# The end of a two-block transformer: last pair in halves, token sums on TensorE, table load moved

## The diff under test

The sums of the first three pairs come before the last pair's residual add. The last pair is added in two halves; VectorE, no longer ScalarE, scales its halves; ScalarE squares them one by one. The two last additions of squares are gone: TensorE sums over the channels four slots of squares in eight matmuls into one bank, in between the turns. A square root of one column is placed ahead in ScalarE's program. The first row piece is cut in two, and there are five stores instead of four. In an earlier norm two semaphores are merged into one.

```diff
@@ -2599,12 +2599,12 @@
             after.squares(act, 3)
             st.split_hi(act, N + 1, 0)
         else:
+            after.load_root(act)
             after.hi(act, 1)
             after.squares(act, 1)
+            after.squares(act, 2)
             after.hi(act, 2)
-            after.squares(act, 2)
-            after.squares(act, 3)
-            after.hi(act, 3)
+            after.squares_last(act)
             after.root(act, banks[4])
             after.rows_act(act, banks)
 
@@ -2732,17 +2732,23 @@
         if layer == 0:
             st.split_lo(dve, N, 1)
             after.lo(dve, 2)
-        after.x_add(dve, 3, banks[7])
-        after.square_sum(dve, 1)
         if layer == 0:
+            after.x_add(dve, 3, banks[7])
+            after.square_sum(dve, 1)
             after.lo(dve, 3)
-        after.square_sum(dve, 2)
-        after.square_sum(dve, 3)
-        if layer == 0:
+            after.square_sum(dve, 2)
+            after.square_sum(dve, 3)
             st.split_lo(dve, N + 1, 0)
         else:
+            after.square_sum(dve, 1)
+            after.square_sum(dve, 2)
+            after.x_add_last(dve, banks[7])
+            after.hi_last(dve)
             after.inverse(dve)
             after.rows_dve(dve, banks)
+
+
+ROW_PIECES = ((0, 0, 256), (0, 256, 512), (1, 0, 512))
 
 
 class FinalNorm(Norm):
@@ -2758,19 +2764,60 @@
                                              bias=self.K.cst("zero"), scale=self.gain[:, k:k + 1])
         last.then_inc(self.K.sem("scaled"), 1)
 
+    def load_root(self, act):
+
+        self.nc.scalar.activation(self.K.RSALL[:, 0:1], self.K.cst("one"), ACT.Sqrt, bias=self.K.cst("zero"))
+
+    def x_add_last(self, dve, bank):
+        self.wait_out(dve, 3)
+        for j in range(2):
+            x = self.K.X[:, 6 + j, :]
+            self.nc.vector.tensor_tensor(x, x, bank[:, j * T:(j + 1) * T], ALU.add).then_inc(self.K.sem("x_new"), 1)
+
+    def hi_last(self, dve):
+        for j in range(2):
+            k = 6 + j
+            dve.wait_ge(self.K.sem("x_new"), 4 * self.n + j)
+            self.nc.vector.tensor_scalar(self.scaled[:, k * T:(k + 1) * T], self.K.X[:, k, :], self.gain[:, k:k + 1],
+                                         None, ALU.mult).then_inc(self.K.sem("scaled_last"), 1)
+
+    def squares_last(self, act):
+        act.wait_ge(self.K.sem("square_sum"), 4 * self.n + 1)
+        for j in range(2):
+            act.wait_ge(self.K.sem("x_new"), 4 * self.n + j)
+            self.nc.scalar.activation(self.K.SQ[:, 1, j * T:(j + 1) * T], self.K.X[:, 6 + j, :], ACT.Square,
+                                      bias=self.K.cst("zero")).then_inc(self.K.sem("squares"), 1)
+
+    def turn_tile(self, pe, banks, k):
+        for t in range(NT):
+            last = self.nc.tensor.transpose(banks[2 * t + k // 4][:, (k % 4) * P:(k % 4 + 1) * P],
+                                            self.scaled[:, k * T + t * P:k * T + (t + 1) * P], self.K.cst("ident"))
+        return last
+
+    def token_sums(self, pe, bank, slot, j, first=False, final=False):
+
+        for t in range(NT):
+            last = self.nc.tensor.matmul(bank[:, t:t + 1], self.K.SQ[:, slot, j * T + t * P:j * T + (t + 1) * P],
+                                         self.K.cst("ones")[:, 0:1], start=(first and t == 0),
+                                         stop=(final and t == NT - 1))
+        return last
+
     def turn(self, pe, banks):
-        for p in range(4):
+        for p in range(3):
             pe.wait_ge(self.K.sem("scaled"), p + 1)
-            for k in (2 * p, 2 * p + 1):
-                for t in range(NT):
-                    last = self.nc.tensor.transpose(banks[2 * t + k // 4][:, (k % 4) * P:(k % 4 + 1) * P],
-                                                    self.scaled[:, k * T + t * P:k * T + (t + 1) * P], self.K.cst("ident"))
-        last.then_inc(self.K.sem("out_turned"), 1)
-        pe.wait_ge(self.K.sem("square_sum"), 4 * self.n + 4)
-        for t in range(NT):
-            last = self.nc.tensor.matmul(banks[4][:, t:t + 1], self.K.SQ[:, 2, t * P:(t + 1) * P],
-                                         self.K.cst("ones")[:, 0:1], start=True, stop=True)
-        last.then_inc(self.K.sem("rms_sum"), 1)
+            self.turn_tile(pe, banks, 2 * p)
+            self.turn_tile(pe, banks, 2 * p + 1)
+        pe.wait_ge(self.K.sem("square_sum"), 4 * self.n + 2)
+        self.token_sums(pe, banks[4], 0, 0, first=True)
+        self.token_sums(pe, banks[4], 0, 1)
+        pe.wait_ge(self.K.sem("squares"), 4 * self.n + 4)
+        self.token_sums(pe, banks[4], 1, 0)
+        pe.wait_ge(self.K.sem("scaled_last"), 1)
+        self.turn_tile(pe, banks, 6)
+        pe.wait_ge(self.K.sem("squares"), 4 * self.n + 5)
+        self.token_sums(pe, banks[4], 1, 1, final=True).then_inc(self.K.sem("rms_sum"), 1)
+        pe.wait_ge(self.K.sem("scaled_last"), 2)
+        self.turn_tile(pe, banks, 7).then_inc(self.K.sem("out_turned"), 1)
 
     def root(self, act, bank):
         act.wait_ge(self.K.sem("rms_sum"), self.n + 1)
@@ -2788,8 +2835,8 @@
     def rows_act(self, act, banks):
         self.wait_rs(act)
         act.wait_ge(self.K.sem("out_turned"), 1)
-        for h in range(2):
-            self.nc.scalar.activation(self.out_tile(0, h), banks[h][:, :], ACT.Copy,
+        for h, a, b in ROW_PIECES:
+            self.nc.scalar.activation(self.out_tile(0, h)[:, a:b], banks[h][:, a:b], ACT.Copy,
                                       scale=self.K.RS[:, 0:1]).then_inc(self.K.sem("rows0"), 1)
 
     def rows_dve(self, dve, banks):
@@ -2799,12 +2846,14 @@
                                          ALU.mult).then_inc(self.K.sem("rows1"), 1)
 
     def store(self, sp, out):
-        for h in range(2):
-            for t in range(NT):
-                sp.wait_ge(self.K.sem(f"rows{t}"), h + 1)
-                sp.dma_start(out[0, t * P:(t + 1) * P, h * 512:(h + 1) * 512],
-                             self.out_tile(t, h)).then_inc(self.K.sem("stored"), 16)
-        sp.wait_ge(self.K.sem("stored"), 16 * 2 * NT)
+        for x, (h, a, b) in enumerate(ROW_PIECES):
+            sp.wait_ge(self.K.sem("rows0"), x + 1)
+            sp.dma_start(out[0, 0:P, h * 512 + a:h * 512 + b],
+                         self.out_tile(0, h)[:, a:b]).then_inc(self.K.sem("stored"), 16)
+            if x < 2:
+                sp.wait_ge(self.K.sem("rows1"), x + 1)
+                sp.dma_start(out[0, P:2 * P, x * 512:(x + 1) * 512], self.out_tile(1, x)).then_inc(self.K.sem("stored"), 16)
+        sp.wait_ge(self.K.sem("stored"), 16 * (len(ROW_PIECES) + 2))
 
 
 def program(nc, io, out):
```

More of the change, by code:

```diff
@@ L472, in scaled_mean @@
     def scaled_mean(self, dve, bank):
-        RS, step = self.K.RSALL, self.K.sem("scaled_mean")
+        RS, step = self.K.RSALL, self.K.sem("norm_steps")
         dve.wait_ge(self.K.sem("scaled_rms_sum"), 1)
@@ L479, in second_root @@
     def second_root(self, act):
-        act.wait_ge(self.K.sem("scaled_mean"), 2)
+        act.wait_ge(self.K.sem("norm_steps"), 2)
         self.nc.scalar.activation(self.K.RSALL[:, :], self.K.RSALL[:, :], ACT.Sqrt, scale=1.0 / D,
@@ L484, in second_inverse @@
     def second_inverse(self, dve):
-        RS, step = self.K.RSALL, self.K.sem("second_rs")
+        RS, step = self.K.RSALL, self.K.sem("norm_steps")
         dve.wait_ge(self.K.sem("second_rms"), 1)
         self.nc.vector.reciprocal(RS[:, :], RS[:, :]).then_inc(step, 1)
-        dve.wait_ge(step, 1)
+        dve.wait_ge(step, 3)
         self.nc.vector.tensor_tensor(RS[:, :], RS[:, :], self.R1[:, :], ALU.mult).then_inc(self.K.sem("rs"), 1)
```

## What the kernel has to compute

```python
def rms_norm_2(x, g):
    xf = x.astype(jnp.float32)
    y = xf * lax.rsqrt(jnp.mean(xf * xf, axis=-1, keepdims=True) + NORM_EPS)
    return (y * g.astype(jnp.float32)).astype(x.dtype)

def second_block(x, mem, norm_g, w_in, mem_norm_g, w_mem_kv, w_out, final_norm_g):
    ...
        mixed = jnp.concatenate([o_sb, o_mb, o_mem], axis=-1)
        x = x + jnp.einsum('btc,cd->btd', mixed, w_out[layer])
    return rms_norm_2(x, final_norm_g)
```

## Baseline

| | |
|---|---|
| time, median of 3 runs (lowest to highest) | 946.13 us (945.95 to 946.43) |
| the profiled execution's own time | 944.86 us |
| its span | 943.1 us |
| TensorE matmul busy | 923.0 us, 98% |
| VectorE busy | 680.2 us, 72% |
| ScalarE busy | 555.3 us, 59% |
| HBM read, written | 147.26 MB, 1.05 MB |

### Its profile

The page is one execution under the profiler, slowest core; times in us unless marked ns, Lnnn a source line. Parts: engine busy times, 40 slices in busy tenths (PEclk is TensorE's granted clock), DMA queues, the critical chain, the costliest instruction groups (busy, mean ns, idle before and its releaser), DMA issues.

```text
span 943.1 us, 20419 instructions
## 1 busy us (share of the span) xinstructions
PE 923.0 (98%) x8864; PEld 872.0 (92%) x8864; DVE 680.2 (72%) x972; ACT 555.3 (59%) x851; POOL 7.6 (1%) x12
## 2 busy tenths in 40 slices
PE   8899999999999999999999999999999999999996
PEld 7888789999999999878999999999989899989896
DVE  6898667766664589966677667448789679688675
ACT  6873466644443488446655445338587667585665
POOL 0010000000000001000000000000000000000000
PEclk9999999999999999999999999999999999999998
DMA  9442015575555544211366655554444335444231
GB/s 323 160 166 85 5 49 218 196 261 197 184 204 194 180 149 149 107 47 47 135 230 247 224 200 203 181 199 158 150 164 134 115 133 185 157 172 149 98 134 68
DMA packets 23145, 149.89 MB, mean 159 GB/s; under 512 B 2576, under 2 KB 2832, under 8 KB 6032
## 3 DMA queue, kind: packets, MB, share of 16 engines
q1 hardware_dynamic: 23056, 148.59, 44.1%
HBM read 147.26 MB, written 1.05 MB: 157 GB/s over the span
## 4 chain that ended last, share of the span: by engine, by line
PE 70%; DVE 18%; ACT 8%; issue 2%; DMA 1%; DVEq 0%; SPq 0%; ACTq 0%
PE bank L1895 8%; PE bank L1896 8%; PE bank L1897 8%; DVE w_lo L276 5%; PE bank L2128 4%; PE bank L1918 3%; PE bank L1917 3%; PE bank L1919 3%; PE bank L2130 3%; PE bank L2129 3%; ACT w_hi L270 2%; PE bank L2160 2%; PE bank L2161 1%; PE bank L2162 1%; PE bank L1058 1%
## 5 line engine op out<-in xcount | busy, mean ns | idle before, releaser
L276 DVE TENSOR_TENSOR w_lo<-w_raw,w_hi 128x1024 fp32r<-128x1024 f32 x256 | 305.9, 1224 | 107.0 <-ACT w_hi L270 106.2
L270 ACT ACTIVATE w_hi<-w_raw 128x1024 fp32r<-128x1024 f32 x256 | 259.4, 1054 | 207.9 <-PE bank L1897 105.6
L1895 PE MATMUL bank<-act_hi,w_hi 128*128 128x256 f32 x704 | 194.5, 276 | 0.0
L1896 PE MATMUL bank<-act_lo,w_hi 128*128 128x256 f32 x704 | 194.3, 276 | 0.0
L1897 PE MATMUL bank<-act_hi,w_lo 128*128 128x256 f32 x704 | 194.3, 276 | 0.0
L1895 PEld LDWEIGHTS bank<-act_hi,w_hi 128*128 128x128 f32 x704 | 132.2, 188 | 0.1
L1896 PEld LDWEIGHTS bank<-act_lo,w_hi 128*128 128x128 f32 x704 | 132.2, 188 | 0.0
L1897 PEld LDWEIGHTS bank<-act_hi,w_lo 128*128 128x128 f32 x704 | 132.2, 188 | 0.0
L2128 PE MATMUL bank<-act_hi,w_hi 128*128 128x256 f32 x352 | 99.7, 283 | 0.7 <-ACT proj_v L2369 0.5
L2130 PE MATMUL bank<-act_hi,w_lo 128*128 128x256 f32 x352 | 97.4, 277 | 0.0
L2129 PE MATMUL bank<-act_lo,w_hi 128*128 128x256 f32 x352 | 97.4, 277 | 0.0
(11 more groups left out here) (372 smaller groups left out, 1995.0 us busy)
## 6 DMA issues: line engine op xcount, KB each, us to landing
w_raw<-in_w_ffn SPq DMA_DIRECT2D x66, 1024.0 KB, 4.8
w_raw<-in_w_mix SPq DMA_DIRECT2D x62, 1024.0 KB, 4.9
small_w<-in_small SPq DMA_DIRECT2D x2, 1280.0 KB, 7.7
w_raw<-in_w_mix SPq DMA_DIRECT2D x8, 256.0 KB, 5.8
x_res<-in_x_channels SPq DMA_DIRECT2D x4, 256.0 KB, 5.6
probs<-in_w_mix SPq DMA_DIRECT2D x2, 512.0 KB, 8.2
probsT<-in_w_mix SPq DMA_DIRECT2D x1, 1024.0 KB, 11.5
mem<-in_mem_channels SPq DMA_DIRECT2D x1, 1024.0 KB, 7.3
```

Source lines behind the costliest of these rows:

```text
L270: self.nc.scalar.activation(hi, self.piece(self.raw_slot(g), p), ACT.Copy).then_inc(self.hi_ready, 1)
L276: self.nc.vector.tensor_tensor(lo, self.piece(self.raw_slot(g), p), hi.bitcast(fp32), ALU.subtract).then_inc(self.lo_ready, 1)
L1895: TE.matmul(o, hi[:, w], HI[:, k, :], start=(k == 0 and x == 0), stop=False)
L1896: TE.matmul(o, hi[:, w], LO[:, k, :], start=False, stop=False)
```

## Timing with the edit

The edit hardly moved the run time (-0.15%).

The changed kernel takes 944.86 us (median of 20 runs, 944.2 to 945.3), the kernel before 946.15 us in the same comparison. The ratio is 0.9985 with a 95% interval of 0.9979 to 0.9992: about 1.3 us less, inside 0.2%. The ratio is taken over all fast runs, so that it need not equal the quotient of the two medians.

What follows compares the result with a forecast made beforehand. The prediction took TensorE to bound the kernel until its last weight chunk, then a tail of about 10 us set by a chain of small steps. Root 0.8 plus first store 0.2, about 1.0 us less, gave 945.1 us, range 944.3 to 945.9.

Steps and rivals of the forecast that it cites:

- the root waits last for its table: In the tail, ScalarE begins the table load only after the last scaled copy; the root follows at 937.39, TensorE's sums ending earlier.
- TensorE will be last: In the changed tail, TensorE's turns and sixteen sum passes end after squares and copies, near 936.5 instead of 937.2.
- the forecast 1.5: In the changed tail, squares and scaled copies of the last pair were expected done near 934.5.
- term of 0.8 us for the root: At the tail's root: it starts when the sums end, near 936.5, 0.8 us ahead of 937.39.
- term of 0.2 us for the halved row piece: At the first store: a piece half as wide is ready some 0.2 us earlier, the fifth store's issue hidden behind transfers.
- way to the slower side: In the tail, TensorE's 30 passes at half speed, near 0.22 us each, giving 948.1 us; slower had chance 0.03.

## Looking back

### Why the prediction was nearly right in size and wrong in two of its terms

The forecast was 945.1 us, made of two terms: the root 0.8 us earlier, and 0.2 us from the halved first row piece. Measured were 944.86 us and a ratio of 0.9985 (0.9979 to 0.9992). The sum was 0.3 us short, and it hides two errors of opposite sign: the root came 1.22 us earlier, and the halved piece brought nothing that shows. That the total came so close is in part luck.

The main cause of the gain is the root's earlier start, 3.20 instead of 4.42 us after the last projection matmul, and a little over half of that comes from the order of VectorE's work. Before, the squares of the last pair waited until VectorE had done the residual add and then an addition of 0.61 us that freed their slot, as the chain that ended last in that kernel shows (start us, us, what):

```profile
...
932.99 0.69 DVE x_res L371
933.68 0.61 DVE squares L398
...
934.38 0.72 ACT squares L390
...
```

Two of the change's parts were put into the kernel before, one after the other. The table load ahead alone brought the root from 4.42 to 4.20 us after the last projection matmul. Moving the first two additions of squares ahead of the last residual add, on top of it, brought it to 3.54 us, 0.66 of the 1.22 us. The remaining 0.34 us to the changed kernel's 3.20 us belong to the halves, the copies on VectorE and the matmul sums; they were not separated. These steps are read from one trace of each kernel; the times, 945.55 and 945.04 us against 945.69 us before, are too close together to show them.

**The step "the root waits last for its table" was right, and worth little.** Before, the load ended at 937.38 and the root began at 937.39, but the token sums had ended only 0.2 us earlier, at 937.17 (start us, us, engine, line, operation, tiles, count):

```profile
...
936.10 1.28 ACT L2777 ACT_TABLE_LOAD   x1
...
936.63 0.54 PE L2771 MATMUL bank<-prm,squares 128*128 128x1 f32 x4
...
```

With the load alone moved, the kernel took 945.55 us against 945.69, with an interval that includes no change. In the changed kernel the load ahead is worth nothing that shows: without it the tail was 8.86 us against 8.82, and the load, which then ran behind the last squares, ended 0.44 us before the root could start. The Trainium skill, page ScalarE: Activation LUTs, section "What ACT_TABLE_LOAD costs", gives 1283 ns for a load and a drain of about 1380 ns beside it. The trace agrees on the load (1.28 us); no drain shows here: in the changed kernel without the load ahead the squares end at 934.89, the load runs from 934.91 to 936.19, and the root starts at 936.63, earlier than 934.89 + 2.66 = 937.55. The measurement decides.

**The step "TensorE will be last" was right.** The squares and copies of the last pair were done 1.46 us after the last projection matmul, near the forecast 1.5, and ScalarE waited another 1.74 us. The chain from the last projection matmul to the root is TensorE's passes without a gap, and eight further passes, issued into columns that nobody reads, moved the root by 0.90 us, and the time by 0.73 us against the changed kernel without the load ahead on the same chip.

**The term of 0.8 us for the root was too small, by the price of a pass and a slip in the sum.** The forecast had the sums end near 936.5, which is 0.89 us ahead of the old root at 937.39, and carried 0.8. The rest is the price: it took 0.12 to 0.14 us for each sum pass, and 0.14 is the 0.56 us of four weight loads divided by four. That stretch holds one whole load of 0.19 us and three steps, since loads overlap, and in the kernel before the clock fell during it; at the full clock four loads took 0.53 us. Back to back, passes stand 0.11 us apart: eight further ones took 0.90 us. Twelve behind the turns took 1.23 us, eleven such steps, since by the trace the first of a group ends within 0.01 us of the turn ahead of it. The sixteen passes and two turns were forecast at 2.2 us and took 1.23 + 0.28 + 0.35 = 1.86 us. The difference of 0.34 us and the slip of 0.09 us make up the 0.42 us by which the term was short, to rounding.

**The term of 0.2 us for the halved row piece failed.** The first store did go out 0.2 us earlier, as forecast. But the fifth issue, which was expected to hide behind the transfers, did not: the last store went out 0.28 us later, counted from the root, and the first transfers ran at about 200 to 335 GB/s instead of some 400. With the piece whole again the kernel took 944.77 us, and 944.75 us as changed, on the same chip, and the last transfer ended 4.94 us after the root's start with whole pieces, and 0.02 us sooner with the halved one. What ends the program is the whole megabyte, not the first store of it.

**The way to the slower side did not come.** It supposed TensorE's passes at half speed. The granted clock was 1.00 from 934.3 to 937.0, the level of 2.4 GHz, and TensorE worked without a pause there. Before, after 1.9 us of idle time, it was 0.80 over the 0.6 us of the sums, and the four passes took 0.54 instead of 0.50 us, so there was little to lose or win by it. Nor does the idle time alone explain the fall: with nothing but the table load moved, TensorE stood idle as long, and the clock over the turns and sums was 1.00. The windows show it (stretch, its us, busy us of PE, PEld, DVE, ACT and POOL, granted clock, DMA share, GB/s), first the sums before, then the kernel with the load moved:

```profile
...
936.60:937.20 0.60, 0.57 (x6) 0.49 (x4) 0.00 (x0) 0.60 (x1) 0.00 (x0) 0.80 0.00 0
...
```

```profile
...
936.84:938.00 1.16, 1.00 (x8) 0.91 (x8) 0.23 (x1) 0.09 (x1) 0.00 (x0) 1.00 0.00 0
...
```

### What to carry to other kernels

When a long step ends the chain, look how shortly before it the next chain ends, and only then price its removal: a load of 1.28 us was worth 0.2 us, since the sums had ended only 0.2 us before it did. Look for the wait that both share: here a buffer that was freed late, by an addition behind the residual add in VectorE's program, held up squares, copies and sums alike. Price back-to-back work by its step, the distance of starts, not by the length of a short burst over its count. And look at the last store when the first one is split: here the first left 0.2 us earlier, the last one 0.28 us later, and the end stayed where it was.

### What the runs showed of the hardware

Two such things were not expected. The stored megabyte ended at the same instant after the root's start, to 0.02 us, whether its first piece left 0.2 us earlier or not, when that piece was half as large. For two stretches of 0.15 us the half piece, with rows of 1 KB, moved at 328 and 335 GB/s while the DMA engines were at a busy share of 0.9, at which whole pieces, with rows of 2 KB, moved 341 to 423 GB/s. Then the rate fell to 198 GB/s at a share of 0.6, which fits a half piece that was moved before the data of the next store came, as that store was issued 0.40 us after the first. What the shorter rows cost and what the gap cost was not measured apart.

And after the square root's table was loaded ahead at 928.28, the scaled copies, the squares and the row pieces ran with no further load: no other load follows it in the program. The Trainium skill, page ScalarE: Activation LUTs, section "Table sets: the hidden batching unit", says that cheap functions such as copy and identity stand in every set; the trace agrees for the root's set, in which the square ran as well.
